# Moving two ScalarE steps inside the attention loop of a two-layer decoder kernel

## The chip, the cores and the metric

The kernel runs on one core of a Trainium2 chip. The metric is the device time of one execution in microseconds (us). The kernel before was run three times: 2535.75, 2541.43 and 2541.90 us, median 2541.43. The profiled execution is the one of 2535.75 us.

The engines are called by name: TensorE (PE in the profile, with its weight loads as PEld), VectorE (DVE), ScalarE (ACT), GpSimd (POOL) and SyncE (SP), which here only issues DMAs.

## What is computed

A two-layer trunk over 2048 prompt tokens and 8 x 8 decode tokens, width 1024. Each layer makes one combined projection, then sliding-window attention (8 query heads, 2 key/value heads of 64, window 128, rotary, learned sinks) and a gated linear recurrence beside it, then an output projection, a layer norm and a gated per-layer embedding. Cut to what matters for the change:

```python
z = einsum('btd,dc->btc', x, w_in)
q, k, v, g_attn, hq, hf, hi, g_hg = split(z)
q, k = rope(q), rope(k)
# per 128-token block: own and preceding block of keys, banded mask
s = einsum(q, k) * HEAD_DIM ** -0.5
m = maximum(max(s), sink)
pexp = exp(s - m)
attn = einsum(pexp / (sum(pexp) + exp(sink - m)), v)
attn = rmsnorm(attn, attn_g) * silu(g_attn)
mix = concat([attn, o_hg]) @ w_out          # o_hg: the recurrence
h = layernorm(DN_ALPHA * x + mix, ln_g, ln_b)
y = h + sigmoid(h @ w_pg) * (p @ w_pp)
```

## The kernel before

Tokens are handled in 17 tiles of 128: tile 0 holds the decode tokens, tiles 1 to 16 the prompt. A layer has three phases, attention, recurrence and output, one behind the other; the change lies in the attention phase, which runs twice (once a layer).

Every large product is made of three float32r matmuls: an operand is split into a high part (a rounded copy, made by ScalarE) and a low part (the rest, a subtraction), and high x high, high x low and low x high are added up. This is done to the activations x and to the weights. For x, `split_high` on ScalarE (L777) writes `xh`, and `split_low` on GpSimd (L701) writes `xl`. The attention phase also prepares the weights of the output phase, which nobody needs before then: 24 chunks of 128 x 1024 a layer, loaded by SP, rounded by ScalarE in `high_part` (L863) into `part_high`, reduced by VectorE in `low_part` (L1122) into `part_low`, and both stored back to memory by SP. There is one buffer of each, so ScalarE's `high_part` waits until both stores of the chunk before have landed:

```python
act.wait_ge(*part_in[k].at(16 * i + 16))
wait(act, S["part_st"], 32 * c)
act.activation(part_high[:, :], part[k], ACT.Copy, scale=C["gains"][:, c, :])
```

For some chunks GpSimd first forms sums and differences of blocks of the gate weights (`combine`, L729 to L736) in the chunk's buffer.

One step of the loop handles tile n = 2j + k. The order in each engine's queue is written out by hand, and engines wait for each other by semaphores. Per step:

- TensorE: k and v projection of tile n + 1 (24 matmuls of 256 columns; waits for `xl` of that tile and for v of the tile before to be copied out by ScalarE), transposes of q and k, values of tile n - 1, scores of tile n (L1241), q projection, first half of the gate projection, transposes of the gate and of the probabilities (L1251), second half of the gate projection.
- VectorE: row maxima in two halves of four heads (L980, then the small L963 and L966), row sums of squares, division of the probabilities in two halves (L994, L997, L1005), low part of the step's even chunk (L1122), rotation of tile n + 1 (L952 to L956), gated output, unfolding of the transposed probabilities (L1017), gates (L1044, L989), low part of the odd chunk (L1122).
- ScalarE: copies, then the part that the change touches, then v copied out (`copy_v`, L789), tanh of the gate (L783) and the high part of the odd chunk.
- GpSimd: split of x for tile n + 2 (L701), sum of the rotation (L710), inverse root (L717), block sums.
- SP: store of the even chunk, load of x, stores of the mixed output, store of the odd chunk.

Of the two chunks that a step handles, "even" is the first one and "odd" the second. The steps inside the hardware loop (`Fori`, six turns of two steps) and no others handle chunks; the step before the loop has none. `exps` (L827, L830) makes the exponentials of the probabilities in two halves of four heads, each ended by a 128x4 exponential of the sinks (L830).

Of the kernel before, what the change touches and what calls it, by code (L numbers as in the profile page):

```python
# [91 lines left out]
def wait(eng, signal, value):  # L92

    if not isinstance(value, int) or value > 0:
        eng.wait_ge(*signal.at(value))
# [118 lines left out]
def from_memory(tile, layer):  # L214

    if layer == 0:
        return tile.rearrange("p c (i t) -> p c i t", i=4)
    return tile.rearrange("p c t -> p (c t)").rearrange("p (i c t) -> p c i t", i=4, c=KC)


def in_tokens(tile):

    return tile.rearrange("p c (i t) -> p c i t", i=4)
# [252 lines left out]
def attention_phase(nc, block, layer, C, dram, S, weights, following, lead, given, prior, tables):  # L476
# [7 lines left out]
    with ExitStack() as ctx:  # L484
# [287 lines left out]
        def _(act):  # L772
            def split_high(j, k):
                n = 2 * j + k
                act.wait_ge(*(S["x_in0"], S["x_in1"])[k].at(16 * j + 16))
                wait(act, S["z_g"], n - 1)
                act.activation(in_tokens(xh[k][:, :, :]), from_memory(xraw[k][:, :, :], layer), ACT.Copy).then_inc(S["x_high"].sem, 1)  # L777

            def gate_tanh(j, k):
                n = 2 * j + k  # L780
                act.wait_ge(*S["z_g"].at(n + 1))
                wait(act, S["gate_done"], n)
                act.activation(th[:, :], Zg, ACT.Tanh, scale=0.5).then_inc(S["tanh_done"].sem, 1)  # L783

            def copy_v(j, k):
                n = 2 * j + k
                act.wait_ge(*S["rope_mul"].at(n + 1))
                wait(act, S["v_moved"], n)
                act.activation(vz[:, :], Z[:, QK:QK + KVW], ACT.Copy).then_inc(S["v_copied"].sem, 1)  # L789

            def move_v(j, k):

                n = 2 * j + k
                act.wait_ge(*S["v_copied"].at(n + 1))
                wait(act, S["pv_done"], n)
                if isinstance(n, int) and n == 2:
                    act.wait_ge(*S["vn_in"].at(16 * (1 + DEC_BATCH)))
                    act.wait_ge(*S["win_st"].at(16 * (2 + 2 * DEC_BATCH)))
                if isinstance(n, int) and n == 0:
                    act.activation(v[0][0:64, :], vz[0:64, :], ACT.Copy).then_inc(S["v_moved"].sem, 1)  # L800
                else:
                    act.activation(v[k][0:64, :], vz[0:64, :], ACT.Copy)
                    act.activation(v[1 - k][64:P, :], vz[64:P, :], ACT.Copy).then_inc(S["v_moved"].sem, 1)

            def copy_qkT(j, k):
                n = 2 * j + k
                act.wait_ge(*S["qkT_ps"].at(n + 1))
                if isinstance(n, int) and n == 0:

                    act.activation(q_dec.rearrange("p b h t -> p h b t"),  # L810
                                   qkT[:, 0:AW].rearrange("p (h b t) -> p h b t", h=4, t=DEC_SEQ)[:, :, 0:DEC_BATCH, :],
                                   ACT.Copy)
                else:
                    act.activation(qT[:, :, :], qkT[:, 0:AW], ACT.Copy)
                    if k == 0:
                        act.activation(kT[:, 2, :], qkT[:, AW:QK], ACT.Copy)
                act.activation(kT[:, k, :], qkT[:, AW:QK], ACT.Copy).then_inc(S["qkT_sb"].sem, 1)

            def exps(j, k):

                n = 2 * j + k
                for s in range(KV):
                    act.wait_ge(*S["sinkd_done"].at(KV * n + s + 1))
                    wait(act, S["pT_ps"], KV * n - 1 + s)
                    wait(act, S["den_done"], KV * n - 1 + s)
                    for h in range(4 * s, 4 * s + 4):
                        act.activation(probs[:, h, :], scores[:, h, own], ACT.Exp, bias=nmax[:, h:h + 1],  # L827
                                       scale=SCALE, accum_out=rowsum[:, h:h + 1])
                    heads = slice(4 * s, 4 * s + 4)
                    act.activation(sinke[:, heads], sinkd[:, heads], ACT.Exp).then_inc(S["exp_done"].sem, 1)  # L830

            def copy_attnT(j, k):
                n = 2 * j + k
                act.wait_ge(*S["pv_done"].at(n + 1))
                if not isinstance(n, int) or n > 2:
                    act.wait_ge(*S["uT_out"].at(n - 1))
                for half in range(2):
                    copy = act.activation(attnT[k][:, :, 64 * half:64 * half + 64], valued(n, half), ACT.Copy)
                copy.then_inc(S["attnT_done"].sem, 1)
                wait(act, S["ms_done"], n)  # L840
                for half in range(2):
                    square = act.activation(squared[:, :, 64 * half:64 * half + 64], valued(n, half), ACT.Square)
                square.then_inc(S["squared"].sem, 1)
# [13 lines left out]
            def high_part(i, which):  # L857

                c, k = 4 * i + which, which
                act.wait_ge(*S["gains_in"].at(16))  # L860
                act.wait_ge(*part_in[k].at(16 * i + 16))
                wait(act, S["part_st"], 32 * c)
                act.activation(part_high[:, :], part[k], ACT.Copy, scale=C["gains"][:, c, :]).then_inc(S["w_high"].sem, 1)  # L863

            def step(j, k, i=None):

                copy_qkT(j, k)
                copy_attnT(j - 1 + k, 1 - k)
                move_v(j, k)
                split_high(j + 1, k)  # L870
                exps(j, k)
                if i is None:
                    first_gate()
                else:
                    high_part(i, 2 * (1 - k))
                copy_v(j + k, 1 - k)
                gate_tanh(j + k, 1 - k)
                if i is not None:
                    high_part(i, 1 + 2 * (1 - k))

            def first_gate():

                act.wait_ge(*S["gT_ps"].at(1))
                act.activation(mixT[0][:, :, :], gate_bank(0), ACT.Copy).then_inc(S["uT_out"].sem, 1)
# [25 lines left out]
            copy_v(1, 0)  # L910
            gate_tanh(1, 0)
            step(1, 0)
            with act.Fori(2, PAIRS) as j:
                step(j - 1, 1, j - 2)
                step(j, 0, j - 2)
# [2053 lines left out]
```

## Time and profile before

| | us | share |
|---|---|---|
| median of 3 runs | 2541.43 | |
| the profiled execution | 2535.75 | |
| its span | 2533.9 | |
| TensorE matmuls busy | 2488.7 | 98% |
| TensorE weight loads busy | 2054.4 | 81% |
| VectorE busy | 1758.4 | 69% |
| GpSimd busy | 1174.9 | 46% |
| ScalarE busy | 1112.2 | 44% |

The span is the time from the first to the last profiled instruction; the execution is 1.9 us longer. Busy shares are averages over phases with different limits, so they say only where to look. The row of TensorE's granted clock shows nine tenths or more in all 40 slices. The attention loop of the first layer lies at about 90 to 318 us, that of the second at about 1347 to 1577 us. The start of an instruction in the trace is the time at which it was issued to its engine: if it can't go on at once, it looks long.

### The profile page before, as it was taken

The page shows a single profiled execution, that of the slowest core. Times are in us where ns is not written, and L with a number is a line of the kernel's source. Part 1 is how long each engine was busy: PE and PEld are TensorE (multiplying, and loading weights), DVE is VectorE, ACT ScalarE, POOL GpSimd, SP SyncE. Part 2 cuts the span into 40 slices and gives each one's busy share as a digit, 9 for nine tenths or more (in the row PEclk, how much of TensorE's full clock was granted, in tenths as well). Part 3 has the DMA queues.
Part 4 walks back from the last instruction along what each step waited for, and adds up shares of the span by engine and source line. Part 5 has one row for each costly group of instructions (what it writes and reads, how often), then busy time and mean ns, then how long its engine had stood idle before and what let it go on. Part 6 is the DMA issues. An engine that isn't in the chain of part 4 may idle for free. (4 is left out here: it accounts for less than half of the span.)

```text
span 2533.9 us, 55309 instructions
## 1 busy us (share of the span) xinstructions
PE 2488.7 (98%) x20706; PEld 2054.4 (81%) x20706; DVE 1758.4 (69%) x3230; ACT 1112.2 (44%) x2542; POOL 1174.9 (46%) x1119
## 2 busy tenths in 40 slices
PE   8999989999999999999999999899999999999998
PEld 6888868888888788878888888688888887887887
DVE  5788877777767677654558888767777676866333
ACT  4455555555555511133334455555555554102322
POOL 2234415555555511487422343265555555116863
PEclk9999999999999999999999999999999999999999
DMA  5455561011100488765743555510111005977532
GB/s 183 159 185 176 181 216 41 26 47 44 47 31 26 174 291 297 270 205 184 253 156 131 177 193 181 190 35 31 43 44 50 31 33 190 318 270 261 176 133 91
DMA packets 176100, 365.45 MB, mean 144 GB/s; under 512 B 19104, under 2 KB 98464, under 8 KB 170272
## 3 DMA queue, kind: packets, MB, share of 16 engines
q1 hardware_dynamic: 175504, 363.11, 41.7%
q8 instruction: 112, 1.84, 0.3%
q14 instruction: 52, 0.43, 0.1%
q10 hardware_dynamic: 432, 0.08, 0.0%
HBM read 227.14 MB, written 137.89 MB: 144 GB/s over the span
## 5 line engine op out<-in xcount | busy, mean ns | idle before, releaser
L1966 PE MATMUL r_Z<-w_rec_parts,w_rec_xh 128*128 128x512 f32 x1920 | 611.2, 399 | 1.3 <-PE r_O L2112 0.8
L1966 PEld LDWEIGHTS r_Z<-w_rec_parts,w_rec_xh 128*128 128x128 f32 x1920 | 348.6, 188 | 71.9 <-issue 2.4
L1966 PE MATMUL r_Z<-w_rec_parts,w_rec_xl 128*128 128x512 f32 x960 | 376.4, 392 | 0.0
L124 PE MATMUL a_Z<-w_attn_high,w_attn_xh 128*128 128x512 f32 (+1 forms) x816 | 297.5, 365 | 12.0 <-DVE w_attn_low L211 10.5
L124 PE MATMUL a_Z<-w_attn_low,w_attn_xh 128*128 128x512 f32 (+1 forms) x816 | 290.0, 355 | 0.0
L124 PE MATMUL a_Z<-w_attn_high,w_attn_xl 128*128 128x512 f32 (+1 forms) x816 | 290.0, 355 | 0.0
L1668 ACT ACTIVATE r_E<-r_E 128x512 f32<-128x512 f32 x230 | 145.4, 632 | 296.0 <-DVE r_E L1824 293.6
L1559 POOL TENSOR_TENSOR r_qE<-r_qT,r_E 128x256 f32<-128x256 f32 x230 | 183.8, 799 | 193.4 <-ACT r_E L1668 129.1
L1966 PEld LDWEIGHTS r_Z<-w_rec_parts,w_rec_xl 128*128 128x128 f32 x960 | 180.4, 188 | 39.4
L1559 POOL TENSOR_TENSOR r_kE<-r_kT,r_E 128x256 f32<-128x256 f32 x230 | 200.0, 869 | 0.0
L124 PEld LDWEIGHTS a_Z<-w_attn_high,w_attn_xh 128*128 128x128 f32 x816 | 154.7, 190 | 43.6 <-issue 21.9
L124 PEld LDWEIGHTS a_Z<-w_attn_high,w_attn_xl 128*128 128x128 f32 x816 | 154.7, 190 | 22.3
L124 PEld LDWEIGHTS a_Z<-w_attn_low,w_attn_xh 128*128 128x128 f32 x816 | 155.0, 190 | 19.7
L710 POOL TENSOR_TENSOR a_qk<-a_by_cos,a_by_sin 128x640 f32<-128x640 f32 x34 | 53.4, 1572 | 252.0 <-DVE a_by_sin L956 252.0
L1823 DVE TENSOR_TENSOR r_E<-r_G 128x256 f32<-128x256 f32 x230 | 140.6, 611 | 41.8 <-POOL r_kE L1559 40.1
L1841 DVE COPY_PREDICATED r_near<-near,r_LV 128x64 f32<-128x64 int32 x166 | 42.7, 257 | 162.5 <-PE r_LV L2026 108.2
L2361 POOL TENSOR_SCALAR o_ve<-o_mv 128x1 f32<-128x1 f32 x34 | 37.7, 1109 | 253.7 <-DVE o_mv L2551 249.8
L701 POOL TENSOR_TENSOR w_attn_xl<-w_attn_xraw,w_attn_xh 128x1024 fp32r<-128x1024 f32 x33 | 79.3, 2403 | 161.3 <-ACT w_attn_xh L777 161.3
L2422 ACT ACTIVATE o_mh<-o_mraw 128x1024 fp32r<-128x1024 f32 x28 | 29.8, 1063 | 255.7 <-DMA o_mraw<-dram_mixT 100.6
L1824 DVE TENSOR_TENSOR r_E<-r_G 128x256 f32<-128x256 f32 x230 | 141.3, 614 | 0.0
L2378 POOL TENSOR_TENSOR o_bl<-o_tmp,o_bh 128x512 fp32r<-128x512 f32 x82 | 108.8, 1341 | 66.4 <-ACT o_bh L2438 66.4
L827 ACT ACTIVATE w_attn_probs<-a_SC,a_nmax 128x128 f32<-128x128 f32 x256 | 90.4, 366 | 88.9 <-DVE a_sinkd L966 87.9
(347 smaller groups left out, 6343.6 us busy)
## 6 DMA issues: line engine op xcount, KB each, us to landing
dram_h_rows<-o_hb SPq DMA_DIRECT2D x34, 512.0 KB, 4.4
o_raw<-dram_hT SPq DMA_DIRECT2D x34, 512.0 KB, 4.3
o_hb<-dram_h_rows SPq DMA_DIRECT2D x34, 512.0 KB, 3.7
dram_y_all<-o_hb SPq DMA_DIRECT2D x34, 512.0 KB, 4.5
w_attn_xraw<-dram_xT SPq DMA_DIRECT2D x33, 512.0 KB, 5.5
w_rec_slot<-dram_w_in SPq DMA_DIRECT2D x16, 1024.0 KB, 8.4
o_mraw<-dram_mixT SPq DMA_DIRECT2D x32, 512.0 KB, 5.9
dram_hT<-o_hT SPq DMA_DIRECT2D x128, 128.0 KB, 2.6
```

Of the source, the lines that this page charges most:

```text
L124: mm = pe.matmul(out, a[:, c, :], b[:, c, :], start=(first and c == chunks[0] and a is xh and b is wh), stop=(last and c == chunks[-1] and ...
L701: pool.tensor_tensor(in_tokens(xl[k][:, :, :]), from_memory(xraw[k][:, :, :], layer), in_tokens(xh[k][:, :, :].bitcast(F32)), ALU.subtract ...
L710: pool.tensor_tensor(qk[:, :], by_cos[:, :], by_sin[:, :], ALU.add).then_inc(S["rope_sum"].sem, 1)
L827: act.activation(probs[:, h, :], scores[:, h, own], ACT.Exp, bias=nmax[:, h:h + 1], scale=SCALE, accum_out=rowsum[:, h:h + 1])
L1559: op = pool.tensor_tensor(to, halves(flat(q_or_k), h)[half], halves(E[i][:, :], h)[half], ALU.mult)
L1668: act.activation(E[l % 2][:, :], E[l % 2][:, :], ACT.Exp).then_inc(S["level_exp"].sem, 1)
L1823: dve.tensor_tensor(to1, mid, first, ALU.subtract)
L1824: dve.tensor_tensor(to2, second, mid, ALU.subtract).then_inc(S["level_sub"].sem, 1)
L1841: op = dve.copy_predicated(near[:, :, :].rearrange("p g (n s t) -> p g n s t", s=2, t=h)[:, :, :, 1, :], mask, src[:, 0:GH * NEAR // 2].re ...
L1966: mm = pe.matmul(banks[what], x[:, c, :], w[:, cols[what]], start=(c == 0 and x is xh[k] and w is wh[c]), stop=(c == KC - 1 and x is xl[k]))
L2361: pool.tensor_scalar(ve[:, :], mv[:, 1:2], 1.0, EPS, ALU.mult, ALU.add).then_inc(S["ve_done"].sem, 1)
L2378: pool.tensor_tensor(in_order(bl[k]), in_blocks(of), in_order(bh[k]).bitcast(F32), ALU.subtract)\
```

## The change

In ScalarE's step, the split of x for tile n + 2 moves from before the exponentials to behind them. In the loop, the high part of the even chunk moves from behind the exponentials to before them. In the step before the loop (`i is None`) only the split moves. The last steps, written out behind the loop, are as they were.

```diff
@@ -867,12 +867,12 @@
                 copy_qkT(j, k)
                 copy_attnT(j - 1 + k, 1 - k)
                 move_v(j, k)
+                if i is not None:
+                    high_part(i, 2 * (1 - k))
+                exps(j, k)
                 split_high(j + 1, k)
-                exps(j, k)
                 if i is None:
                     first_gate()
-                else:
-                    high_part(i, 2 * (1 - k))
                 copy_v(j + k, 1 - k)
                 gate_tanh(j + k, 1 - k)
                 if i is not None:
```

ScalarE's queue in the first step of the loop, first layer, before (`w_attn_xh` is the high part of x, `w_attn_probs` the probabilities, `w_attn_part_high` the high part of a weight chunk; ISA and REGISTER_ALU rows are waits and their register work):

```order
L777 ACTIVATE w_attn_xh<-w_attn_xraw 128x1024
L823 ISA
L95 REGISTER_ALU
L827 ACTIVATE w_attn_probs,a_rowsum<-a_SC,a_nmax 128x128 x4
L830 ACTIVATE a_sinke<-a_sinkd 128x4
L823 REGISTER_ALU
L827 ACTIVATE w_attn_probs,a_rowsum<-a_SC,a_nmax 128x128 x4
L830 ACTIVATE a_sinke<-a_sinkd 128x4
L861 ISA
L95 ISA
L863 ISA
L863 ACTIVATE w_attn_part_high<-w_attn_part,gains 128x1024
```

The same place in the changed kernel:

```order
L863 ACTIVATE w_attn_part_high<-w_attn_part,gains 128x1024
L823 ISA
L95 REGISTER_ALU
L827 ACTIVATE w_attn_probs,a_rowsum<-a_SC,a_nmax 128x128 x4
L830 ACTIVATE a_sinke<-a_sinkd 128x4
L823 REGISTER_ALU
L827 ACTIVATE w_attn_probs,a_rowsum<-a_SC,a_nmax 128x128 x4
L830 ACTIVATE a_sinke<-a_sinkd 128x4
L775 ISA
L95 REGISTER_ALU
L777 ACTIVATE w_attn_xh<-w_attn_xraw 128x1024
```

The two 128x1024 instructions have changed places around the two groups of exponentials; each has its waits (L861 to L863, L775 and L95) with it. VectorE's queue is the same in both kernels; what stands around the even chunk's low part there, in the same step (`a_rden` is the reciprocal of the denominators, `a_by_cos` the first half of the rotation):

```order
L1005 TENSOR_TENSOR w_attn_probs<-w_attn_probs,a_rden 128x512
L994 TENSOR_TENSOR a_den<-a_rowsum,a_sinke 128x4
L997 RECIPROCAL a_rden<-a_den 128x4
L1005 TENSOR_TENSOR w_attn_probs<-w_attn_probs,a_rden 128x512
L1122 SCALAR_TENSOR_TENSOR w_attn_part_low<-w_attn_part,gains,w_attn_part_high 128x1024
L952 TENSOR_TENSOR a_by_cos<-a_Z,a_cos 128x10x32 x2
```

Nothing moved on it, nor on TensorE, GpSimd and SP: only when these instructions are released can change.

## Rows read from the trace of the kernel before

**Rows 1.** Busy time of the engines in the first layer's loop, with the granted clock.
```profile
core 0: us, PE busy (x) PEld busy (x) DVE busy (x) ACT busy (x) POOL busy (x), PEclk, DMA share, GB/s
90.00:318.00 228.00, 228.00 (x1673) 190.54 (x1670) 202.34 (x348) 117.78 (x380) 86.39 (x60) 1.00 0.53 179
```

**Rows 2.** Waits, 90 to 318 us: who waited for whom, total us, times, longest.
```profile
ACT w_attn_probs L827 <- DVE a_sinkd L966: 34.1, 12, 2.9
...
ACT w_attn_part_high L863 <- DMA dram_g_parts<-w_attn_part_low: 13.6, 8, 1.8
...
ACT w_attn_part_high L863 <- DMA dram_w_parts<-w_attn_part_low: 6.4, 4, 2.0
```

**Rows 3.** Timeline of TensorE: start us, us, instruction; two k/v projections begin.
```profile
156.07 1.04 PE L1251 MATMUL a_SC<-ident,w_attn_probs 128*128 128x128 f32 x8
...
159.69 0.28 PE L124 MATMUL a_Z<-w_attn_high,w_attn_xh 128*128 128x256 f32 x1
...
178.65 0.28 PE L124 MATMUL a_Z<-w_attn_high,w_attn_xh 128*128 128x256 f32 x1
```

**Rows 4.** Timeline of ScalarE in one loop step; in brackets the idle time before.
```profile
147.71 1.06 ACT L777 ACTIVATE w_attn_xh<-w_attn_xraw 128x1024 fp32r<-128x1024 f32 x1
151.62 0.37 ACT L827 ACTIVATE w_attn_probs<-a_SC,a_nmax 128x128 f32<-128x128 f32 x1 [2.85 <-DVE a_sinkd L966]
...
154.60 0.21 ACT L830 ACTIVATE a_sinke<-a_sinkd 128x4 f32<-128x4 f32 x1
154.69 1.16 ACT L863 ACTIVATE w_attn_part_high<-w_attn_kcT,gains 128x1024 fp32r<-128x1024 f32 x1
159.01 0.28 ACT L789 ACTIVATE a_vz<-a_Z 128x128 f32<-128x128 f32 x1 [3.16 <-DVE a_by_sin L956]
...
162.47 1.15 ACT L863 ACTIVATE w_attn_part_high<-a_part,gains 128x1024 fp32r<-128x1024 f32 x1 [1.99 <-DMA dram_w_parts<-w_attn_part_low]
```

**Rows 5.** Timeline of VectorE in the same step.
```profile
144.29 1.28 DVE L1122 SCALAR_TENSOR_TENSOR w_attn_part_low<-w_attn_part,gains,w_attn_part_high 128x1024 fp32r<-128x1024 f32 x1
...
148.96 2.29 DVE L963 SCALAR_TENSOR_TENSOR a_nmax<-a_top,a_nsink 128x4 f32<-128x4 f32 x1
...
155.50 0.69 DVE L1005 TENSOR_TENSOR w_attn_probs<-w_attn_probs,a_rden 128x512 f32<-128x512 f32 x1
156.10 1.28 DVE L1122 SCALAR_TENSOR_TENSOR w_attn_part_low<-w_attn_kcT,gains,w_attn_part_high 128x1024 fp32r<-128x1024 f32 x1
...
163.78 2.37 DVE L1122 SCALAR_TENSOR_TENSOR w_attn_part_low<-a_part,gains,w_attn_part_high 128x1024 fp32r<-128x1024 f32 x1 [0.29 <-ACT w_attn_part_high L863]
```

**Rows 6.** Timeline of GpSimd in the same step.
```profile
148.85 2.39 POOL L701 TENSOR_TENSOR w_attn_xl<-w_attn_xraw,w_attn_xh 128x1024 fp32r<-128x1024 f32 x1 [6.59 <-ACT w_attn_xh L777]
...
163.80 1.27 POOL L732 TENSOR_TENSOR w_attn_part<-w_attn_vc,w_attn_kc 128x512 f32<-128x512 f32 x1
```

**Rows 7.** Timeline of VectorE and GpSimd three steps earlier, near 91.8 us.
```profile
91.74 0.16 DVE L963 SCALAR_TENSOR_TENSOR a_nmax<-a_top,a_nsink 128x4 f32<-128x4 f32 x1
...
91.81 2.40 POOL L701 TENSOR_TENSOR w_attn_xl<-w_attn_xraw,w_attn_xh 128x1024 fp32r<-128x1024 f32 x1 [7.95 <-ACT w_attn_xh L777]
```

**Rows 8.** Timeline of VectorE and GpSimd before the second layer's attention.
```profile
1269.65 1.48 DVE L211 TENSOR_TENSOR w_attn_low<-w_attn_whole,w_attn_high 128x1280 fp32r<-128x1280 f32 x1
...
1270.55 2.84 POOL L701 TENSOR_TENSOR w_attn_xl<-w_attn_xraw,w_attn_xh 128x1024 fp32r<-128x1024 f32 x1 [13.16 <-ACT w_attn_xh L777]
...
1271.05 3.68 DVE L211 TENSOR_TENSOR w_attn_low<-w_attn_whole,w_attn_high 128x1280 fp32r<-128x1280 f32 x1
```

**Rows 9.** Timeline of ScalarE and VectorE in the first prompt step, VectorE waiting.
```profile
57.94 0.21 ACT L830 ACTIVATE a_sinke<-a_sinkd 128x4 f32<-128x4 f32 x1
...
58.19 0.16 DVE L994 TENSOR_TENSOR a_den<-a_rowsum,a_sinke 128x4 f32<-128x4 f32 x1 [0.63 <-ACT a_sinke L830]
...
58.60 0.69 DVE L1005 TENSOR_TENSOR w_attn_probs<-w_attn_probs,a_rden 128x512 f32<-128x512 f32 x1
```

**Rows 10.** DMA issues: out<-in, count, KB each, median us from issue to landing.
```profile
dram_g_parts<-w_attn_part_low SPq DMA_DIRECT2D x28, 512.0 KB, 4.3
...
dram_w_parts<-w_attn_part_low SPq DMA_DIRECT2D x20, 512.0 KB, 4.0
```

## The prediction

> **What bounds the kernel now.** I read the busy shares of the page first (TensorE 98%), then busy time in the stretch that the edit touches. In 90 to 318 us, the twelve loop steps of the first layer's attention, TensorE is busy for all 228.00 us at a granted clock of 1.00 [rows 1]. The list of waits for that stretch holds no wait of TensorE: ScalarE, VectorE and GpSimd wait for one another while TensorE goes on [rows 2]. One step takes 178.65 - 159.69 = 18.96 us [rows 3], on TensorE alone. So nothing that makes the other engines quicker can shorten a step, and the question is how much later they may become before TensorE waits. The narrowest place is the projection of the next token tile's k and v (first matmul at 159.69), which needs v copied out by ScalarE L789; that ends at 159.01 + 0.28 = 159.29 [rows 3, 4]. Slack: 0.40 us. L789 follows the rotation, which follows the low part L1122 on VectorE [rows 4, 5].
>
> I count from E, the start of a step's first exponential (151.62 in the step shown). Before: POOL's split ends before E, the second division runs at E + 3.88, the even low part ends at 157.38 = E + 5.76, the k/v projection starts at E + 8.07, the odd low part ends at 166.15 = E + 14.53 [rows 3 to 5].
>
> **What the edit gives back.** The split of x on ScalarE (L777) at 147.71 releases POOL's L701 at 148.85, and VectorE's 128x4 instruction L963, issued at 148.96, then takes 2.29 us and ends with it at 151.25 [rows 4 to 6]; the same form took 0.16 at 91.74, issued 0.07 before POOL's L701 [rows 7]. With L777 behind the exponentials this block of some 2.1 us is gone and the row maxima are ready about 149.4. This is worth nothing in time by itself: TensorE has no idle time there to lose. At most 1 us in all I allow for the ragged steps.
>
> **What it adds, 1: the high part ahead of the exponentials.** The high part L863 overwrites a single buffer, so it waits until the previous chunk's two stores have landed. Before, the even one came after the exponentials and never waited; only the odd one did, 12 times, 13.6 + 6.4 = 20.0 us [rows 2]. Now the even one stands where ScalarE comes free about 147.7. The previous low part ended at 144.29 + 1.28 = 145.57 [rows 5]. A low-part store lands 4.0 or 4.3 us after issue (medians), issue is some 0.4 after the low part [rows 10]; check: low part ends 157.38, odd high part starts 162.47, 5.1 [rows 4, 5]. I take 4.75 from low part to next high part (bounds 4.4 and 5.3). The even high part would start about 150.2, end 151.4, and the exponentials start where they did. But now there is a closed chain through the step: exponentials, division, even low part, store, odd high part, odd low part, store, even high part, exponentials. What is queued behind the waiting high part is everything of ScalarE, first the exponentials.
>
> **What it adds, 2: a new place for POOL's split.** After the edit ScalarE goes from the last small exponential (L830, 154.60 = E + 2.98) into L777 as it now goes into L863, 0.09 later; L777 takes 1.06, POOL follows 0.08 behind: POOL asks at L830 + 1.23 = E + 4.21 [rows 4, 6]. VectorE, when it waits for the exponentials, starts L994 at L830's start + 0.25 and the division L1005 at + 0.66 (57.94, 58.19, 58.60) [rows 9]; the division takes 0.69 and the next instruction is issued 0.60 after it starts (155.50, 156.10) [rows 5], so the even low part asks at L830 + 1.26. POOL is 0.03 us ahead, while the division is just ending. The nearest rows for that: VectorE ran L211 back to back, POOL's L701 was issued at 1270.55 in the middle of one that ended at 1271.13, got in between, and the next L211, issued at 1271.05, took 3.68 instead of 1.48 [rows 8]. I therefore let POOL win. The low part then begins about when L701 ends less 0.13 (1273.39 against 1274.74 - 1.48 = 1273.26) [rows 8]: E + 4.21 + 2.39 - 0.13 = E + 6.47, and ends at E + 7.75, 2.0 later than before.
>
> The Trainium skill, "SBUF — State Buffer", section "Who interferes with whom", says that a VectorE instruction with two SBUF inputs contends with a GpSimd instruction that reads SBUF, that whoever issues first has the shared pair for the whole instruction, and that the other is fully blocked. The low part has two such inputs. By that rule, the trace agrees (2.29 for 0.16), and 0.03 us of issue order decides between my forecast and the first rival.
>
> **The sum.** Even low part ends E + 7.75; odd high part starts 4.75 later, E + 12.5, and ends E + 13.65; odd low part from E + 13.8 to E + 15.1, plus 0.35 on average for POOL's sums of gate blocks that hold it up (1.09 in the step shown, 163.78 [rows 5, 6], little or nothing in most); store 4.75: even high part at E + 20.2; next exponentials 1.1 later, E + 21.3. The steps before the gate sums begin are shorter, so I take 21.1 on average against 18.96: 2.1 more in each of the 11 intervals between a layer's 12 loop steps, 23.5 us. At the start the first E is 2.1 earlier, which takes that off; at the end the k/v projection stands at E + 9.7 instead of E + 8.07 (rotation 2.0 later, of which the 0.4 slack goes), which adds 1.6. That is 23.0 us a layer; the shorter first steps make me take 22.5, and 45 us for two layers. The first step of each layer's phase and the tail carry no even high part: nothing. The x loads behind the store on SP move with it, by 2 us, and their split now stands 4 us or more later, so they stay hidden. Against the profiled execution: 2535.75 + 45 = 2581. The three runs have a median of 2541.43, which gives 2586; I say 2583. Bounds of the sum: with 4.4 a store, 20.4 a step, +31; with 5.3, 22.2 a step, +70; the medians speak for the middle.
>
> **Rivals.**
> 1. VectorE keeps the shared access for the low part and POOL's split waits behind it. For: a lead of 0.03 us is small, and at 91.74 VectorE with a lead of 0.07 had its way [rows 7]. Against: rows 8, where the waiting POOL went in between. Then the low part ends at E + 5.55, odd high part E + 10.3 to 11.5, odd low part at E + 12.0 (VectorE's own work), with 0.35 ends at E + 13.65, next exponentials at E + 19.5. That is 0.5 too long, 11 times, less 2.1 and less 0.4 of slack: 3 us a layer, +6: 2547, which no measurement here tells from no change. It decides if the low part asks before POOL: this is the case on the other side.
> 2. POOL gets in ahead of the second division itself in part of the steps (where row maxima run late). For: in the step shown the second division starts at E + 3.88, 0.24 later than its inputs allow, because VectorE was behind [rows 5, 9]. Then the probabilities' transposes, at 156.07 with the division ending 156.19 [rows 3, 5], stop TensorE too. About 1 us more per step, 24 times: +68, 2609.
> 3. The gain without the price: the exponentials are earlier, the stores land in time, TensorE stays full: -1 us, 2540. Against: the closed chain above has two store times of over 4 us in it.
>
> **How the numbers follow.** 0.3% is 7.6 us, about what a measurement of this kernel tells from no change. Forecast (POOL wins) 0.68; rival 1 0.15; rival 2 0.10; rival 3 0.07. Slower by over 0.3%: 0.68 + 0.10 and a third of rival 1, 0.83. Same: the rest of rival 1 and most of rival 3, 0.14. Faster: 0.03. The likeliest case's own range is 2568 to 2600; 8 in 10 needs some of rival 1 below and of rival 2 above: 2546 to 2604.
>
> **What the changed profile would show.** In the stretch of the loop: TensorE idle for some 2 us a step, nearly all at L124 released by ScalarE's v copy L789; the even L1122 of 3.4 to 3.6 us instead of 1.28, L963 back at 0.16; POOL's L701 starting 1.2 us after L830; ScalarE's L863 waiting for the store before the exponentials as well, about twice as many waits as before; step pitch about 21. Under rival 1 the even L1122 stays at 1.28 and L701 takes 3.4. What would make me wrong: a pitch that stays 18.96, which means that the chain through the two stores is shorter than I sum it.

## The result and the profile after

| | before | after |
|---|---|---|
| median, us (4 runs each) | 2541.49 | 2581.72 |
| lowest and highest, us | 2535.75, 2541.9 | 2575.69, 2583.75 |
| the profiled execution, us | 2535.75 | 2583.14 |
| its span, us | 2533.9 | 2581.3 |

The ratio is 1.016, with a 95% interval of 1.0137 to 1.0183: the changed kernel is 40.2 us slower by the medians. The forecast was 2583.

First TensorE's share of the page of the changed kernel, then busy time from the first to the last scores L1241 of each layer's attention (columns as in [rows 1], where the loop of before is busy without a gap), then when these scores run, from the view of one line (count, duration in ns as least/median/most, first and last start in us).

```profile
PE 2500.4 (97%) x20706; PEld 2059.3 (80%) x20706; DVE 1778.2 (69%) x3230; ACT 1105.5 (43%) x2542; POOL 1177.5 (46%) x1119
...
50.50:359.30 308.80, 292.14 (x2103) 239.85 (x2102) 242.83 (x430) 140.44 (x474) 99.98 (x73) 0.99 0.48 163
1335.60:1642.10 306.50, 293.06 (x2101) 241.42 (x2102) 242.46 (x430) 141.20 (x474) 99.99 (x73) 0.98 0.48 165
...
L1241 PE MATMUL a_SC<-a_kT,a_qT x512: 322/322/373, 50.5 to 359.3; 64*64 64x192 f32 x171
...
L1241 PE MATMUL a_SC<-a_kT,a_qT x512: 322/322/373, 1335.6 to 1642.1; 64*64 64x192 f32 x171
```

TensorE idles 16.7 us in the first layer's attention and 13.4 us in the second's. The passes take 308.8 and 306.5 us. The same passes of before ran from 51.3 to 337.2 and from 1308.9 to 1595.8, 285.9 and 286.9 us, so the two layers give 22.9 + 19.6 = 42.5 us. The two profiled executions differ by 47.4; where the other 5 are is the last experiment's matter.

Who waits for whom in the loop now, 90 to 341 us (total us, times, longest), the rows that answer to [rows 2]:

```profile
ACT a_vz L789 <- DVE a_by_sin L956: 62.2, 12, 5.4
ACT w_attn_part_high L863 <- DMA dram_g_parts<-w_attn_part_low: 36.1, 13, 3.8
...
ACT w_attn_part_high L863 <- DMA dram_w_parts<-w_attn_part_low: 24.9, 10, 4.0
...
PE a_Z L124 <- ACT a_vz L789: 16.0, 11, 2.0
```

The store waits of L863 are 23 and 61.0 us, where [rows 2] has 12 and 20.0. TensorE, which had no wait in the list, has eleven at L124, released by ScalarE's copy of v. The exponentials' wait for the row maxima, 34.1 us before, has sunk to a single one of 0.4 us.

The step that answers to [rows 3 to 6], by the timeline (start us, duration us, instruction, idle time before it): ScalarE, VectorE, GpSimd, TensorE.

```profile
151.72 1.15 ACT L863 ACTIVATE w_attn_part_high<-w_attn_kcT,gains 128x1024 fp32r<-128x1024 f32 x1 [2.10 <-DMA dram_w_parts<-w_attn_part_low]
152.78 0.35 ACT L827 ACTIVATE w_attn_probs<-a_SC,a_nmax 128x128 f32<-128x128 f32 x1
...
155.62 0.23 ACT L830 ACTIVATE a_sinke<-a_sinkd 128x4 f32<-128x4 f32 x1
155.72 1.09 ACT L777 ACTIVATE w_attn_xh<-w_attn_xraw 128x1024 fp32r<-128x1024 f32 x1
161.97 0.28 ACT L789 ACTIVATE a_vz<-a_Z 128x128 f32<-128x128 f32 x1 [5.16 <-DVE a_by_sin L956]
164.85 1.15 ACT L863 ACTIVATE w_attn_part_high<-a_part,gains 128x1024 fp32r<-128x1024 f32 x1 [2.12 <-DMA dram_w_parts<-w_attn_part_low]
...
172.29 1.15 ACT L863 ACTIVATE w_attn_part_high<-w_attn_part,gains 128x1024 fp32r<-128x1024 f32 x1 [2.80 <-DMA dram_w_parts<-w_attn_part_low]
173.35 0.35 ACT L827 ACTIVATE w_attn_probs<-a_SC,a_nmax 128x128 f32<-128x128 f32 x1
...
150.90 0.16 DVE L963 SCALAR_TENSOR_TENSOR a_nmax<-a_top,a_nsink 128x4 f32<-128x4 f32 x1
...
156.29 0.69 DVE L1005 TENSOR_TENSOR w_attn_probs<-w_attn_probs,a_rden 128x512 f32<-128x512 f32 x1
156.91 3.43 DVE L1122 SCALAR_TENSOR_TENSOR w_attn_part_low<-w_attn_kcT,gains,w_attn_part_high 128x1024 fp32r<-128x1024 f32 x1
...
166.33 1.51 DVE L1122 SCALAR_TENSOR_TENSOR w_attn_part_low<-a_part,gains,w_attn_part_high 128x1024 fp32r<-128x1024 f32 x1
...
156.88 2.38 POOL L701 TENSOR_TENSOR w_attn_xl<-w_attn_xraw,w_attn_xh 128x1024 fp32r<-128x1024 f32 x1 [12.59 <-ACT w_attn_xh L777]
...
162.39 0.36 PE L124 MATMUL a_Z<-w_attn_high,w_attn_xh 128*128 128x256 f32 x1 [0.60 <-ACT a_vz L789]
...
182.95 0.35 PE L124 MATMUL a_Z<-w_attn_high,w_attn_xh 128*128 128x256 f32 x1 [1.37 <-ACT a_vz L789]
```

Here E is 152.78. The split and the low part can't run at once here, so one of them waits: "the shared access" is short for what they wait for. GpSimd asks for it at 156.88, VectorE's even low part at 156.91, 0.03 us later; GpSimd has it, and the low part ends at 160.34 = E + 7.56. From there one can walk round the closed chain: 4.51 us to the odd high part (164.85), odd low part until 167.84 = E + 15.06, 4.45 us to the next even high part (172.29), 1.06 to the next E at 173.35. That is 20.57 us. The k/v projection at E + 9.61 has waited.

The first exponential of the first and of the last of the twelve loop steps of the first layer:

```profile
91.45 0.37 ACT L827 ACTIVATE w_attn_probs<-a_SC,a_nmax 128x128 f32<-128x128 f32 x1 [0.44 <-DVE a_sinkd L966]
...
322.22 0.35 ACT L827 ACTIVATE w_attn_probs<-a_SC,a_nmax 128x128 f32<-128x128 f32 x1
```

Over the 11 intervals that is 20.98 us a step. In the second layer they stand at 1376.66 and 1605.51, 20.80 a step. Before, the same exponentials ran from 94.39 to 303.31 and from 1352.04 to 1561.54, 18.99 and 19.05 a step.

### The profile page after: what moved, and what is told of

It is laid out like the page before. It is cut to its first block and busy times, and to the rows that moved or that the text cites. A ratio compares the mean times of both kernels' runs of the same rounds, so it can differ in the third digit from the quotient of the medians.

```text
span 2581.3 us, 55309 instructions
## 1 busy us (share of the span) xinstructions
PE 2500.4 (97%) x20706; PEld 2059.3 (80%) x20706; DVE 1778.2 (69%) x3230; ACT 1105.5 (43%) x2542; POOL 1177.5 (46%) x1119
## 5 line engine op out<-in xcount | busy, mean ns | idle before, releaser
L124 PE MATMUL a_Z<-w_attn_high,w_attn_xh 128*128 128x512 f32 (+1 forms) x816 | 301.4, 369 | 39.9 <-ACT a_vz L789 28.8
L124 PE MATMUL a_Z<-w_attn_high,w_attn_xl 128*128 128x512 f32 (+1 forms) x816 | 292.7, 359 | 0.0
L124 PE MATMUL a_Z<-w_attn_low,w_attn_xh 128*128 128x512 f32 (+1 forms) x816 | 292.6, 359 | 0.0
L124 PEld LDWEIGHTS a_Z<-w_attn_high,w_attn_xh 128*128 128x128 f32 x816 | 157.1, 193 | 77.2 <-issue 39.6
L124 PEld LDWEIGHTS a_Z<-w_attn_high,w_attn_xl 128*128 128x128 f32 x816 | 157.5, 193 | 22.2
L124 PEld LDWEIGHTS a_Z<-w_attn_low,w_attn_xh 128*128 128x128 f32 x816 | 157.8, 193 | 19.4
L1581 POOL TENSOR_SCALAR r_ms<-r_ssq 128x4 f32<-128x4 f32 x34 | 12.8, 376 | 236.1 <-ACT r_kh L1701 186.1
L2686 PE MATMUL o_HT<-o_block_high,o_bh 128*128 128x512 f32 x272 | 107.8, 396 | 11.4 <-DVE o_s L2581 8.3
```

What stands on the lines that cost most here:

```text
L124: mm = pe.matmul(out, a[:, c, :], b[:, c, :], start=(first and c == chunks[0] and a is xh and b is wh), stop=(last and c == chunks[-1] and ...
L2686: mm = pe.matmul(bank[k], a[:, c, :], b[:, c, :], start=(not onto and c == 0 and a is bh[of] and b is wh), stop=(c == KC // 2 - 1 and a is ...
```

## The experiments

The theory: two effects are needed together. (a) GpSimd's split of x takes the shared access ahead of the even low part, which makes that 2.1 us late. (b) The even high part stands ahead of the exponentials and waits for a store, which closes the chain through both stores, so that lateness comes round again. The rival theories: (a) alone, the late copy of v, or (b) alone costs the time. E is the start of a step's first exponential, as in the prediction; "even" and "odd" are the step's first and second chunk. A step's length below is the mean over the 11 intervals, as above.

### e1_split_last: exponentials, high part, split

Neither effect: the low part is issued before GpSimd asks, and the high part doesn't stand ahead of the exponentials. Against the kernel before:

```diff
-                split_high(j + 1, k)
                 exps(j, k)
+                if i is not None:
+                    high_part(i, 2 * (1 - k))
+                split_high(j + 1, k)
                 if i is None:
                     first_gate()
-                else:
-                    high_part(i, 2 * (1 - k))
```

> Only the split of x moves: exponentials, high part of the even chunk, split. The even high part does not wait in front of the exponentials, so there is no closed chain through the two stores; POOL's split is issued some 1.1 us later than in the changed kernel, behind the even low part. Theory A (a closed chain through two stores, lengthened by POOL's split getting in ahead of the even low part): same time as before, -2 to +2 us, even L1122 at 1.28, POOL's L701 the one that waits, L963 at 0.16. Theory B (the late split of x is what costs, because the next projection gets its low part late): most of the 40 us stays.

Measured: 2538.38 us against 2538.47, ratio 1.0003 (0.9988 to 1.0018). From its timeline:

```profile
153.94 1.27 DVE L1122 SCALAR_TENSOR_TENSOR w_attn_part_low<-w_attn_kcT,gains,w_attn_part_high 128x1024 fp32r<-128x1024 f32 x1
...
154.69 2.76 POOL L701 TENSOR_TENSOR w_attn_xl<-w_attn_xraw,w_attn_xh 128x1024 fp32r<-128x1024 f32 x1 [14.15 <-ACT w_attn_xh L777]
```

GpSimd asks 0.75 us after the low part and pays the wait itself (2.76, where [rows 6] has 2.39). A step takes 18.97 us in both layers, where the kernel before had 18.99 and 19.05, and this gains nothing that can be measured. What the edit gives back, the block of L963, is worth nothing, as the prediction has it.

### e2_split_then_high: exponentials, split, high part

(a) without (b). Against the kernel before:

```diff
-                split_high(j + 1, k)
                 exps(j, k)
+                split_high(j + 1, k)
+                if i is not None:
+                    high_part(i, 2 * (1 - k))
                 if i is None:
                     first_gate()
-                else:
-                    high_part(i, 2 * (1 - k))
```

> Order exponentials, split of x, high part of the even chunk. POOL's split now collides with the even low part just as in the changed kernel, but the even high part stands behind the exponentials, so no store is waited for ahead of them. Theory A: the collision alone costs nothing, since the exponentials start 2 us earlier than before (the small L963 is not held up) and nothing carries the delay into the next step: -2 to +3 us, although the even L1122 shows 2.3 us or more. Theory C (the collision alone costs, by the late rotation and the copy of v): 1.5 us a step, +35 us or so.

Measured: 2539.33 us, ratio 0.9998 (0.9983 to 1.0013).

```profile
152.69 2.61 POOL L701 TENSOR_TENSOR w_attn_xl<-w_attn_xraw,w_attn_xh 128x1024 fp32r<-128x1024 f32 x1 [11.51 <-ACT w_attn_xh L777]
...
153.80 2.58 DVE L1122 SCALAR_TENSOR_TENSOR w_attn_part_low<-w_attn_kcT,gains,w_attn_part_high 128x1024 fp32r<-128x1024 f32 x1 [0.75 <-ACT w_attn_part_high L863]
```

E is 148.47 here, and the low part ends at 156.38 = E + 7.91, even later than in the changed kernel. It costs nothing: the steps take 19.03 and 19.02. In this order no store is waited for ahead of the next exponentials. A late low part alone is not the cause.

### e5_high_only: split, high part, exponentials

(b) without (a): the split stays where it was, the high part goes ahead of the exponentials. Against the kernel before:

```diff
                 split_high(j + 1, k)
+                if i is not None:
+                    high_part(i, 2 * (1 - k))
                 exps(j, k)
                 if i is None:
                     first_gate()
-                else:
-                    high_part(i, 2 * (1 - k))
```

> Only the high part of the even chunk moves: split of x, high part, exponentials; the split stays where it was. The chain through the two stores is closed, without the collision at the even low part and without the split's 1.06 us behind the high part. Theory A: odd low part ends about E + 13.2, store 4.2 to 5.1, high part 1.1: 19.0 us a step on average, so the chain only just fits: 0 to +5 us, the even high part waiting for its store in most steps. If waiting for the store ahead of the exponentials costs by itself, +15 or more.

Measured: 2542.76 us against 2542.77, ratio 0.9995 (0.9982 to 1.0008).

```profile
148.79 2.30 DVE L963 SCALAR_TENSOR_TENSOR a_nmax<-a_top,a_nsink 128x4 f32<-128x4 f32 x1
...
149.43 1.15 ACT L863 ACTIVATE w_attn_part_high<-w_attn_kcT,gains 128x1024 fp32r<-128x1024 f32 x1 [0.84 <-DMA dram_w_parts<-w_attn_part_low]
151.45 0.37 ACT L827 ACTIVATE w_attn_probs<-a_SC,a_nmax 128x128 f32<-128x128 f32 x1 [0.87 <-DVE a_sinkd L966]
...
ACT w_attn_probs L827 <- DVE a_sinkd L966: 4.1, 3, 1.6
```

The chain through the stores is there, and the even high part waits 0.84 us. In this step the exponentials start another 0.87 later, when the row maxima are ready, so here the chain has slack left. But that is the exception: the last row, of the waits from 90 to 341 us, has only 3 such waits in the first layer, and in 17 of the 24 steps of both layers the exponentials wait 0.04 us or less for anything but the high part. There the chain has no slack. The steps take 19.11 and 19.07, so the chain just fits: it is some 0.1 us longer than TensorE's 18.96. With e1 and e2, each half alone is worth nothing, and only both together cost 40 us.

### e3_high_split_exps: high part, split, exponentials

(b) again, with the split behind the high part but ahead of the exponentials, so that ScalarE has two long operations between the store's landing and E. Against the kernel before:

```diff
+                if i is not None:
+                    high_part(i, 2 * (1 - k))
                 split_high(j + 1, k)
                 exps(j, k)
                 if i is None:
                     first_gate()
-                else:
-                    high_part(i, 2 * (1 - k))
```

> Order high part of the even chunk, split of x, exponentials. The even high part waits for the stores ahead of the exponentials as in the changed kernel, but POOL's split runs early in the exponentials and does not meet the even low part. Theory A: the chain through two stores remains, without the 2 us of the collision but with the split's 1.06 us in it: step about 20.0 us, +15 to +25 us against before, half of what the changed kernel costs. Theory C: no collision with the low part, so about +0.

Measured: 2555.2 us against 2538.47 (6 runs, 2548.13 to 2570.52), ratio 1.0056 (1.0034 to 1.0077). That is 17 us by the medians and 14 by the ratio. The trace is that of the slowest execution, 2570.52. Its TensorE's waits, the first two rows from 90 to 347 us, the third in the whole run:

```profile
PE a_SC L1225 <- ACT a_sinke L830: 3.3, 5, 0.9
PE a_SC L1251 <- DVE w_attn_probs L1005: 3.0, 10, 0.4
...
PE o_HT L2686 <- DVE o_s L2581: 18.2, 2, 15.2
```

The even low part is back at 1.28 us. With the split's 1.05 us in the chain the steps take 20.09 and 19.95, and the place where TensorE waits is another: the transposes of gate and probabilities, right behind the exponentials, and not the copy of v. The listed waits are fewer than the 12 us that the longer steps of this layer add up to; where the rest shows is open. The two passes from first to last scores take 296.2 and 294.7 us, 18.1 more than before; this execution is 34.8 us longer than the profiled one of before. The rest is about what its wait at L2686 in the output phases takes, a place where the last experiment finds a wait that comes without the edit too. So 14, 17 and 18 us stand for the edit, at the lower end of the range expected, which began at 15.

### e4_nudge: the changed kernel with a tiny copy ahead of the split

One ScalarE copy of 128x1, nothing but 0.1 us of delay for the split and for GpSimd behind it. Against the changed kernel:

```diff
                 exps(j, k)
+                act.activation(dec_rows[:, 0:1], C["ident"][:, 0:1], ACT.Copy)
                 split_high(j + 1, k)
```

> The changed kernel with one small ScalarE instruction (128x1, copied to a column nobody reads any more) between the exponentials and the split of x, so that POOL's split is issued 0.1 to 0.2 us later and the even low part asks first. Theory A: the 25 ns by which POOL led in the changed kernel decide; now the even L1122 takes 1.28 us and L701 waits instead; +2 to +12 us against before instead of +40. If the lead of POOL does not decide (the waiting POOL gets in anyway, or the chain through the stores alone costs the 40 us): +35 to +45.

Measured: 2543.73 us, ratio 1.0011 (0.9997 to 1.0025). Its ScalarE, VectorE and GpSimd in one step (lines behind the copy are one higher), and the view of the even low part (one of its two buffers):

```profile
212.27 0.23 ACT L873 ACTIVATE a_dec_rows<-ident 128x1 f32<-128x1 f32 x1
...
213.47 1.28 DVE L1123 SCALAR_TENSOR_TENSOR w_attn_part_low<-w_attn_part,gains,w_attn_part_high 128x1024 fp32r<-128x1024 f32 x1
...
213.53 3.49 POOL L701 TENSOR_TENSOR w_attn_xl<-w_attn_xraw,w_attn_xh 128x1024 fp32r<-128x1024 f32 x1 [7.33 <-ACT w_attn_xh L777]
...
L1123 DVE SCALAR_TENSOR_TENSOR w_attn_part_low<-w_attn_kcT,gains,w_attn_part_high x12: 1276/1277/3410, 117.9 to 1572.9; 128x1024 fp32r<-128x1024 f32 x12
```

The order of the two has turned: GpSimd asks 0.06 us late and takes 3.49 us instead of 2.38, and the low part takes 1.28. It is so in 20 of the 24 loop steps (GpSimd 0.06 to 0.07 behind); in the other 4 VectorE was late itself, by 0.04 to 0.16, and the low part took 3.4. The steps take 19.39 and 19.31. Those four are not all of what is left: the last six intervals of each layer, in which the low part always takes 1.28, still average 19.29 and 19.15. That fits a chain which is a little longer than TensorE's step even without the block. By the medians 5 us remain (3 by the ratio), and the delay of 0.1 us brings back 35 of the 40. This shows (a) by itself, with nothing else moved. It is the first rival of the prediction made to happen, to which the prediction gave 6 us.

### e7_early_store: the changed kernel with the high part stored as soon as it is made

Before, SP waits for the low part and then issues both stores, the high part's first. Now the high part's goes out while VectorE still makes the low part, so that the low part's store has no companion. Against the changed kernel:

```diff
-                sp.wait_ge(*S["w_split"].at(KC + c + 1))
                 for i, of in enumerate((part_high, part_low)):
+                    sp.wait_ge(*S[("w_high", "w_split")[i]].at(KC + c + 1))
```

> The changed kernel, and SP stores each chunk's high part as soon as it is made instead of together with the low part. Same bytes, same transfers, but the low part's store no longer shares the queue with the high part's and should land about 2.8 to 3.3 us after the low part instead of 4.2 to 5.1. Theory A: each of the two stores in the chain gets 1.2 to 1.9 us shorter, while POOL's split still gets in ahead of the even low part (L1122 at 3.4 us): step 19.0 to 19.7, +1 to +13 us against before. Theory C (collision alone): +35 to +40 unchanged.

Measured: 2545.16 us, ratio 1.001 (0.9998 to 1.0022). From its DMA issues, the view of L1122, and the timelines of ScalarE and VectorE:

```profile
dram_g_parts<-w_attn_part_low SPq DMA_DIRECT2D x28, 512.0 KB, 3.3
...
dram_w_parts<-w_attn_part_low SPq DMA_DIRECT2D x20, 512.0 KB, 2.9
...
L1122 DVE SCALAR_TENSOR_TENSOR w_attn_part_low<-w_attn_kcT,gains,w_attn_part_high x12: 3397/3424/3437, 116.0 to 1574.5; 128x1024 fp32r<-128x1024 f32 x12
...
147.98 1.15 ACT L863 ACTIVATE w_attn_part_high<-w_attn_kcT,gains 128x1024 fp32r<-128x1024 f32 x1 [0.53 <-DMA dram_w_parts<-w_attn_part_low]
...
160.55 1.15 ACT L863 ACTIVATE w_attn_part_high<-a_part,gains 128x1024 fp32r<-128x1024 f32 x1 [0.29 <-DMA dram_w_parts<-w_attn_part_low]
...
163.18 1.51 DVE L1122 SCALAR_TENSOR_TENSOR w_attn_part_low<-a_part,gains,w_attn_part_high 128x1024 fp32r<-128x1024 f32 x1
```

GpSimd's precedence is untouched, the low part as long as in the changed kernel, but its store lands after 3.3 and 2.9 us, where [rows 10] has 4.3 and 4.0. The steps take 19.29 and 19.24, 1.7 and 1.6 less than in the changed kernel. In the first layer's averages the way from a low part to the next high part fell from 4.74 and 4.83 to 3.33 and 3.26, 3.0 us in all. Of this 1.3 is lost again, as the odd low part now starts 2.60 after the odd high part instead of 1.32: VectorE was not idle before it in any of the 24 steps, so its own work now sets that stretch, and the first of the two stores has dropped out of the chain. The loss is gone but for what can't be told from nothing. So the store times are as much a part of it as (a); that (b) is needed is shown by e2.

### e6_rotation_first: the changed kernel with the rotation ahead of the even low part

This asks whether the late copy of v, where TensorE is seen to wait, sets the time. VectorE makes the rotation of tile n + 1 first. Against the changed kernel:

```diff
+                rope(j + k, 1 - k)
                 for c in chunks[0:1]:
                     low_part(c, 2 * (1 - k))
-                rope(j + k, 1 - k)
```

> The changed kernel, and on VectorE the rotation of the next tile ahead of the even low part. The rotation, and with it the copy of v that TensorE was seen to wait for, can't be held up by POOL's split any more. Theory A: the wait for the copy of v is only where the long chain surfaces; the even low part still can't end before about E + 7.7, the chain through the stores stays as long, and TensorE waits elsewhere (for the probabilities or the exponentials): +30 to +42 us. Theory C (the late rotation is the cause): -2 to +8 us.

Measured: 2587.02 us, ratio 1.0172 (1.0155 to 1.0189), 44 us: 2 above the range expected. Its timeline, the busy time of the first layer's pass (columns as in [rows 1]), and two rows of TensorE's waits in the whole run:

```profile
194.21 1.15 ACT L863 ACTIVATE w_attn_part_high<-w_attn_kcT,gains 128x1024 fp32r<-128x1024 f32 x1 [4.29 <-DMA dram_g_parts<-w_attn_part_low]
...
200.97 1.86 DVE L1122 SCALAR_TENSOR_TENSOR w_attn_part_low<-w_attn_kcT,gains,w_attn_part_high 128x1024 fp32r<-128x1024 f32 x1
...
209.59 1.53 PE L1241 MATMUL a_SC<-a_kT,a_qT 64*64 64x192 f32 x32 [1.27 <-issue]
...
50.80:358.40 307.60, 291.25 (x2103) 237.97 (x2102) 223.20 (x430) 139.69 (x474) 108.43 (x73) 1.00 0.48 164
...
PE a_SC L1241 <- issue: 23.8, 20, 2.2
...
PE a_SC L1241 <- ACT a_kT L817: 1.5, 2, 0.9
```

The waits for the copy of v, 28.8 us in 20 times over the changed kernel's whole run, have sunk to a single one of 0.8, and nothing is won. The rotation fills the time in which GpSimd has the shared access, and the low part ends at 202.83, with E at 195.26: E + 7.57, the same as before the move (E + 7.56). The chain is as long as it was (21.01 and 20.99 a step), and TensorE now waits in front of the scores. What released them the trace puts down to "issue" 20 times and to ScalarE's copy of k (L817) twice. The copies of q and k stand in ScalarE's queue behind the odd high part, which waited 4.15 us for its store here (it starts at 207.69), and that of k ends at 209.49, just before the scores. This fits but was not tested by itself.

### e8_before_again: the kernel before, one more execution

> The kernel before once more, with a profile: how much of the 7 us that the changed kernel's trace shows longer in the two output phases (TensorE's wait L2686 for o_s, 5.4 and 2.9 us, not there in the first trace of before) comes in the kernel before as well. If it is the execution and not the edit: a wait of 5 us or so at L2686 for o_s in this trace too, or a time of 2535 without it. The loop's step stays at 18.96.

Measured: 2540.97 us.

```profile
L1241 PE MATMUL a_SC<-a_kT,a_qT x512: 322/323/373, 51.1 to 337.1; 64*64 64x192 f32 x171
...
PE o_HT L2686 <- DVE o_s L2581: 8.3, 2, 5.4
```

This execution took 5.2 us more than the one in front of the prediction. Its attention passes take the same (286.0 us, and 286.8 for the second layer, 1312.3 to 1599.1); what is longer lies in the output phases, with a wait at L2686 for VectorE's L2581 that the first profiled execution does not list and that the changed kernel has with the same 8.3 us. So of the 47.4 us between the two profiled executions, 42.5 are in the loops and belong to the edit, and the other 5 can be had without it. The medians' 40.2 agrees within this scatter.

## Why the prediction was right, point by point

- **TensorE has no slack to give, ScalarE's order can only add.** Shown: e1 makes every step regular and gains nothing.
- **L963 back at 0.16.** Yes, in every step, and worth nothing.
- **GpSimd 0.03 us ahead of the even low part.** It was 0.02 to 0.03 ahead in 21 of the 24 steps, 0.13 to 0.26 in three, and it won in all 24. In the step shown both asked 0.11 us earlier after E than forecast (E + 4.10 and + 4.13), since the exponentials took 2.84 us to the last small one instead of the 2.98 read off one step of before. The low part therefore ended at E + 7.56 and not 7.75. The forecast rested on this order, and e4 shows how thin the margin was: with 0.1 us the first rival would have come. Counted from the last small exponential, the forecast was 1.23 for GpSimd and 1.26 for VectorE, and 1.26 and 1.29 came: each was off by as much as the lead itself. That the order came out as forecast was in part luck. The Trainium skill ("SBUF — State Buffer", section "Who interferes with whom") says that the one who issues first has the shared pair for the whole instruction. The trace agrees on both sides: 3.43 for 1.28 with GpSimd 0.03 ahead, 3.49 for 2.38 with GpSimd 0.06 behind.
- **Low part to next high part 4.75 us.** 4.51 and 4.45 in the step shown, which is one of the shorter ones. Over the steps of the first layer the averages are 4.74 for the odd and 4.83 for the even high part, in the second 4.71 and 4.75, and single values lie between 4.1 and 5.3. The 0.4 us from the low part to the issue of its store, for which the prediction names [rows 10], is not in those rows; in the trace of before the low part ends at 157.38 and its store is issued at 157.77.
- **The step, 21.1.** It was 20.98 and 20.80. From the averages of the first layer: 7.59, then 4.74 to the odd high part, 1.32 to the odd low part, 1.41 for that, 4.83 to the even high part and 1.10 to E: 20.99. The mis-sized terms are the end of the even low part (7.59 instead of 7.75) and GpSimd's gate sums, to which I gave 0.35 a step: the odd low part takes 1.41 and 1.34 on average, only 0.13 and 0.06 over 1.28. It took 1.40 and 1.34 in the kernel before as well. The step that I had read it off, with 2.37, was the only one of its 24 so long, so a mean over the steps of before would have given the right term.
- **22.5 us a layer.** 22.9 and 19.6 by the passes of the scores. The second layer's term was 3 too high: its steps had been longer before (19.05 on average, not 18.96) and were 0.18 shorter after than the first layer's, and I had made no difference between the layers. Term by term the forecast was 23.5 for the 11 intervals, 2.1 off at the start and 1.6 on at the end. The intervals gave 21.9 and 19.4; from the first scores to the first E the pass was 2.1 shorter in both layers; from the last E to the last scores it was 3.2 and 2.3 longer. So in the first layer an interval term too high and an end term too low made up for each other.
- **Base.** I put the sum between the profiled execution's 2581 and the median's 2586 and said 2583; the median was 2581.72. That it fits to 1.3 us is luck: the sum was 45 us, the medians differ by 40.2 and the passes by 42.5, and choosing a base between the two hid the difference.
- **Where it shows.** The wait of TensorE is at L124 behind ScalarE's L789, 11 times, the longest 2.0, but 16.0 us in the first layer's loop and not some 2 us in every step; the last section tells of the rest. The wait's place was right and is still not the cause: e6 all but removed this wait and kept the loss.
- **Rivals.** The gain without the price is refuted by the 40 us themselves; e5 and e3 show the chain through the stores that it left out. GpSimd ahead of the second division was not met: all 64 L1005 of the changed kernel take 0.69.

No version beats the kernel before. e1 gives the most regular loop and equals it.

## What to carry to other kernels

An edit that only reorders an engine with time to spare can still close a cycle through that engine, a single buffer and a DMA; then the step is as long as the cycle, and each delay in it counts once a step. Sum the cycle, not the engines: here it was 19.1 us (e5) against TensorE's 18.96 until 2 us of blocking came in, and either the blocking or the store time could be taken out to undo the loss. Read a term of that sum from the mean over the steps, not from one step. The line where the busiest engine is seen to wait says where the lateness arrives, and an experiment that moves that line out of the way (e6) tells whether it is the cause.

## What was not expected

**The granted clock fell, and no step was longer for it.** In this trace TensorE's clock does not stay at 1.00 over the attention as it did before. Busy time and clock in windows of 2 us of the changed kernel (columns as in [rows 1], the clock third from the end):

```profile
224.00:226.00 2.00, 0.18 (x1) 0.00 (x0) 2.00 (x7) 0.27 (x2) 0.23 (x1) 1.00 0.49 183
226.00:228.00 2.00, 1.85 (x14) 1.88 (x15) 2.00 (x4) 0.50 (x2) 2.00 (x3) 0.89 1.01 332
228.00:230.00 2.00, 2.00 (x11) 2.00 (x11) 1.90 (x4) 1.02 (x1) 1.86 (x2) 0.50 0.91 297
230.00:232.00 2.00, 2.00 (x16) 1.58 (x14) 1.46 (x2) 0.77 (x3) 0.00 (x0) 0.75 0.37 106
```

TensorE is busy for 0.18 of 2 us from 224, and after it the clock is at its lower level of 1.2 GHz (0.50) for a stretch whose loss adds up to 0.11 × 2 + 0.50 × 2 + 0.25 × 2 = 1.7 us of TensorE's time. There are two such stretches in the first layer's pass (the second from 333.4, behind the last exponentials of the loop) and three in the second's, 8.5 us together. One would expect them to come on top. But the exponentials on either side of this one, at 216.54 and 237.77, are 21.23 apart, and those around the stretch between 1490 and 1500 us, at 1479.86 and 1500.44, are 20.58 apart; the other two steps with such a stretch take 20.65 and 20.41. The steps of the two layers average 20.98 and 20.80, and the longest takes 21.81, so these four are no longer than others. And e6 settles it: its clock is 1.00 over the first layer's pass, and over the second's as well, with about the same idle time (307.60 - 291.25 = 16.35 us in the first), and its steps take 21.01 and 20.99. The chain sets the step, and in these steps the slow clock fills time in which TensorE would have stood idle. Only for the stretch behind the loop, where the end of the first layer's pass grew by 3.2 us, was this not shown. Nor is idle time by itself enough to bring the clock down, as e6 shows.

Idle time is less than the loss: of the first layer's 22.9 us the pass shows 16.5 as idle time more than before, and the other 6.4 lie in TensorE's busy time. The two stretches could account for 3.4 of them, but e6 has 5.5 us more busy time than before (291.25 against 285.71) without any such stretch, so what the 6.4 are is open.

**The margin that decides.** A lead of 0.02 to 0.03 us won GpSimd the shared access 21 times of 21, and one of 0.06 to 0.07 won it for VectorE 20 times of 20. In these two kernels no tie was seen, and no step where the engine that asked first lost.
